# Query heads turned during the joint attention, and head squares taken from PSUM by ScalarE

## Chip, cores and metric

The kernel runs on one core of one Trainium2 chip. The metric is the device time of one execution in microseconds; the time before is the median of three executions. TensorE is called PE, VectorE DVE, ScalarE ACT, GpSimd POOL and SyncE SP, as in the profile.

## The reference, cut to what matters

The program computes two blocks in a row, in fp32. Block 1 has two layers of a hybrid attention with a gated MLP; the change doesn't touch it. Block 2 has two layers over 256 tokens and 256 context rows, 512 rows in all. A layer normalises the rows, multiplies them by one wide matrix, and splits the product into heads and features:

```python
aq, ak, av, hu, ag, hg = split_cols(p, EVEN_SPLITS)           # layer 0
q = apply_rope(rms_norm(heads(aq, N_Q_HEADS), q_norm), cos, sin)
k = apply_rope(rms_norm(heads(ak, N_KV_HEADS), k_norm), cos, sin)
y_a = global_gqa(q, k, v, k_c, v_c)
y_b = hyena_branch(hu, conv_w, conv_b, w1, b1, w2, b2, freq, w3, d_skip)
```

`rms_norm` of a head needs the sum of the squares of its 64 numbers. Layer 0 is a joint attention of 8 query heads over 2 key heads, beside a branch of long convolutions (`hu`) that begins with a three-tap convolution of each feature. Layer 1 has a windowed attention (8 query heads, 2 key heads) and a neighbourhood attention (8 and 8).

## The kernel before, in words

Every engine has its own program, written out by hand in one order; semaphores join them. All products with weights are done in three fp32r matmuls (lines 617 to 619): high by high, high by low, low by high. A weight quarter of 128x1024 is loaded to `raw`, rounded to its high half by ACT (L1343) and subtracted by DVE for the low half (L1756). There are four slots of such halves. The class `Splits` decides when ACT and DVE do a quarter: each calls `splits.due(...)` at points of its own program, and does all quarters whose slot is free by the named PSUM bank's place in PE's order. In block 2's last two slabs POOL does the low half instead (L2554).

There are 8 PSUM banks. `open_bank` takes the least recently opened one of a given set and lets PE wait until it was emptied. In block 2's attention, scores, turned probabilities and outputs use banks 0 to 4, and feature groups use `GATE_BANKS`, 5 to 7.

**Layer 0 of block 2 (stretch A, from about 1000 us).** PE projects the rows to queries (four row tiles of 512 columns, in the order 2, 3, 0, 1), then to keys and values (four tiles of 256). ACT copies every tile from its bank to SBUF (`copy_out`, L1350). On DVE `heads_norm` (L2083) waits for the copies, squares the four tiles (L2098), sums them per head in one reduction (L2100), lets ACT guess the reciprocal root, refines it, multiplies the tiles by it (L2112) and by the gain (L2118), and rotates the first two tiles. At points named in `dues` it does weight halves in between. It runs first for the queries, then for the keys, whose last step copies each key head twice (L2143).

Meanwhile PE does three of 20 feature groups (`feature_groups`, 24 matmuls of 512 columns each, in banks 5, 6 and 7). Then `turn_heads` transposes the heads (L1019, matmuls with the identity, four tiles per bank): two key banks, then four query banks, in any banks. ACT copies each bank to a high half (L1638) and DVE subtracts it for the low half (L2309), which empties the bank. DVE does these in a hand-made order with the convolutions of the first three feature groups between them (`take_features`, L2172 and L2176), each of which empties a feature bank.

Then `attention2(0, filler, 8)` runs 16 pairs of heads by row tiles, four pairs per query bank. In iteration i PE does the scores of pair i (L1055), turns the probabilities of pair i-1 (L1068), does one feature group as filler, and then the values of pair i-1 (L1092). DVE takes the two maxima (L2205, with a small step at L2207), empties the bank of the values, does the weight halves due, and the convolution of the feature group of the iteration before. ACT does the two exponentials (L1608) and the high halves due.

**Layer 1 (stretch B, from about 1360 us).** The projections follow each other: neighbourhood keys (four tiles, 2, 3, 0, 1), window keys and values (four of 256 columns), window queries (two tiles), neighbourhood queries (two), neighbourhood values (four). DVE's `heads_norm` runs for each of the first four in that order, with weight halves between its steps by `dues`. POOL adds a mask to a bias table at that time, in 16 instructions (L2541). Heads of the neighbourhood attention are already turned within the first iterations of this layer's attention, by the dictionary `late_heads` and `turn_late_heads`, in banks 7 and 6; ACT takes the high half in iteration i, DVE the low half in iteration i+1. The functions below are those of the kernel before.

Of the kernel before, what the change touches and what calls it, by code (L numbers as in the profile page):

```python
# [30 lines left out]
P = 128  # L31
# [180 lines left out]
def two_blocks(nc, A, C, out):  # L212
    ctx = ExitStack()
    with ctx:
# [361 lines left out]
        def _(pe):  # L576
# [435 lines left out]

            def turn_heads(l, j, src, chunks, tiles, per_bank, only=None):
# [8 lines left out]
            def turn_late_heads(j, b):  # L1022

                if j == 2:
                    turn_heads(1, 2, lambda c, t: nq[:, t, c * P:(c + 1) * P], 4, TILES, 2, b)
                else:
                    turn_heads(1, 3, lambda c, t: nk[:, t, c * P:(c + 1) * P], 4, T4, 1, b)

            def attention2(l, filler, per_pair):
# [68 lines left out]
                for i in range(PAIRS + 1):  # L1098
                    ended_in[(2 + l, "at")] = []
                    if i < PAIRS:  # L1100
                        scores(i)
                    if i:
                        second(2 * i - 2)
                        second(2 * i - 1)
                    if l == 1 and i in late_heads:
                        for group in late_heads[i]:
                            turn_late_heads(*group)
                    advance(filler, per_pair if i < PAIRS else 1000)
                    if i:
                        values(i - 1)  # L1110
                    ended_in[(2 + l, i)] = ended_in[(2 + l, "at")]
# [183 lines left out]
        def _(act):  # L1295
# [272 lines left out]

            def take_head_high(j, b, due=True):

                key = ("heads", 1, j, b)
                if due:
                    splits.due(*key)
                act.wait_ge(*filled(*key))
                x = (wqT, wkT, nqT, nkT)[j][0]
                if j % 2:
                    take_high(A_(x[:, b, :], bank(*key)[:, :], ACT.Copy), *key)
                else:
                    take_high(A_(x[:, 2 * b:2 * b + 2, :], bank(*key)[:, :].rearrange("p (a n) -> p a n", a=2), ACT.Copy), *key)

            def attention2(l):
# [9 lines left out]
                for i in range(PAIRS + 1):  # L1591
# [18 lines left out]
                    if i < PAIRS:  # L1610
                        splits.due("s", 2 + l, 2 * i + 1)
                    if l == 1 and i in late_heads:
                        for group in late_heads[i]:
                            take_head_high(*group, due=False)
                    for key in ended_in[(2 + l, i)]:
# [9 lines left out]
            for t in (2, 3, 0, 1):  # L1625
                copy_out(q2[:, t, :], bank("in2", 0, 0, t)[:, :], "in2", 0, 0, t)
            splits.due("in2", 0, 0, 1, ahead=1)
            heads_rsqrt(0, 0, T4 * QH)
            for t in range(T4):
                copy_out(kv2[:, t, :], bank("in2", 0, 1, t)[:, 0:256], "in2", 0, 1, t)  # L1630
# [4 lines left out]
            for j, n in ((1, KVH), (0, QH // 2)):  # L1635
                for b in range(n):
                    act.wait_ge(*filled("heads", 0, j, b))
                    take_high(A_((qT2, kT2)[j][:, 0, b, :], bank("heads", 0, j, b)[:, :], ACT.Copy), "heads", 0, j, b)  # L1638
            attention2(0)
# [51 lines left out]
            for t in (2, 3, 0, 1):  # L1691
                copy_out(nk[:, t, :], bank("in2", 1, 3, t)[:, :], "in2", 1, 3, t)
            splits.due("in2", 1, 3, 1, ahead=1)
            heads_rsqrt(1, 3, T4 * QH)
            for t in range(T4):
                copy_out(kv3[:, t, :], bank("in2", 1, 1, t)[:, 0:256], "in2", 1, 1, t)
            splits.due("in2", 1, 1, T4 - 1, ahead=1)
# [8 lines left out]
            for b in range(KVH):  # L1706
                take_head_high(1, b)
            heads_rsqrt(1, 2, TILES * QH)
            for b in range(2):
                take_head_high(0, b)  # L1710
            for t in range(T4):
# [8 lines left out]
        def _(dve):  # L1720
# [362 lines left out]
            def heads_norm(l, j, x, tiles, heads, g, rope, dup, ready, dues=()):  # L2083
# [11 lines left out]
                x3 = x.rearrange("p t (h d) -> p t h d", h=heads)  # L2095
                sq = work[:, 0:n * DH].rearrange("p (t h d) -> p t h d", t=tiles, h=heads)
# [81 lines left out]

            def take_head_low(j, b):

                key = ("heads", 1, j, b)
                dve.wait_ge(*high_done[key])
                high, low = (wqT, wkT, nqT, nkT)[j]
                if j % 2:
                    run(V.tensor_tensor(low[:, b, :], bank(*key)[:, :], high[:, b, :].bitcast(F32), ALU.subtract), emptied(*key))
                else:
                    k = slice(2 * b, 2 * b + 2)
                    run(V.tensor_tensor(low[:, k, :], bank(*key)[:, :].rearrange("p (a n) -> p a n", a=2), high[:, k, :].bitcast(F32),
                                        ALU.subtract), emptied(*key))

            def attention2(l):
# [61 lines left out]
                for i in range(PAIRS + 2):  # L2253
                    if 1 <= i <= PAIRS:
                        invert_sums(i - 1)
                    if l == 1 and i - 1 in late_heads:
                        for group in late_heads[i - 1]:
                            take_head_low(*group)
                    if i < PAIRS:
# [43 lines left out]

            def take_heads_low(*groups):

                for j, b in groups:
                    dve.wait_ge(*high_done["heads", 0, j, b])
                    x = (qT2, kT2)[j]
                    run(V.tensor_tensor(x[:, 1, b, :], bank("heads", 0, j, b)[:, :], x[:, 0, b, :].bitcast(F32), ALU.subtract),  # L2309
                        emptied("heads", 0, j, b))  # L2310

            before = ended_in[(2, "before")]
            assert len(before) == 3
# [136 lines left out]
            for b in range(KVH):  # L2450
                take_head_low(1, b)
            heads_norm(1, 2, nq, TILES, QH, 4, False, None, [("in2", 1, 2, t) for t in range(TILES)], after_nq[0:2])
            for b in range(2):
                take_head_low(0, b)
            dve.wait_ge(bias_loaded, BIASES * 16)
# [184 lines left out]
```

## Time and profile before

| | |
|---|---|
| median of three executions | 1567.66 us (1566.31 to 1568.97) |
| the profiled execution | 1568.89 us |
| its span, first to last instruction | 1567.1 us |
| busy in the span | PE 95%, DVE 62%, ACT 49%, POOL 6% |
| mean granted clock of PE | 0.984 of full speed |

A timeline row gives start, duration, engine, line, operation, the buffer written, the buffers read, shapes and count; in brackets stands how long the engine was idle just before, and what released it. Rows of the same kind that follow each other are merged, so the duration of a row with x4 is that of all four. A row of a window gives its length, then the busy time of PE, PE's weight loads, DVE, ACT and POOL with counts, then the granted clock of PE (1.00 is 2.4 GHz, 0.50 is 1.2 GHz), the share of the DMA engines and GB/s.

### The profile page before, as it was taken

To read this page: it belongs to the slowest core of one execution; us is meant where nothing else is said; L and a number is where in the kernel's file an instruction comes from. 1 tells how busy PE (TensorE), PEld (TensorE's weight loads), DVE (VectorE), ACT (ScalarE), POOL (GpSimd) and SP (SyncE) were. 2 spreads that over 40 slices of the span, in tenths; PEclk is the share of its full clock that TensorE was granted. 3 is DMA by queue.
4 is the path that set the end of the run, shared out by engine and by line. 5 is a ranking of instruction groups with operands and counts; after the bars stand their busy time and mean duration, and the time that the engine had idled before them with its cause. 6 is when DMAs were issued, how large, how long until landed. Compare 5 with 4: busy or idle time off the path is not lost.

```text
span 1567.1 us, 21532 instructions
## 1 busy us (share of the span) xinstructions
PE 1496.2 (95%) x8288; PEld 1201.6 (77%) x8288; DVE 975.9 (62%) x1759; ACT 773.7 (49%) x1301; POOL 93.8 (6%) x142
## 2 busy tenths in 40 slices
PE   7999998999999999998999999989999999989987
PEld 6887776799887787877789978767775458777866
DVE  4553456766544554455757665685579863688865
ACT  5445785455444445777355554335443102434752
POOL 6050000000000000000000000000000000032210
PEclk9999999999999999999999999999998999999989
DMA  8781334697555754242779555452221001353100
GB/s 277 255 186 64 134 108 169 207 254 203 195 184 177 277 188 135 81 135 96 227 224 245 191 185 164 128 132 64 78 85 55 13 1 54 95 156 108 55 28 28
DMA packets 183412, 220.95 MB, mean 141 GB/s; under 512 B 6587, under 2 KB 103397, under 8 KB 183312
## 3 DMA queue, kind: packets, MB, share of 16 engines
q1 hardware_dynamic: 179088, 211.65, 42.7%
q0 software_dynamic: 3184, 7.93, 2.6%
q8 instruction: 67, 1.10, 0.3%
q14 instruction: 33, 0.27, 0.1%
q10 hardware_dynamic: 1040, 0.00, 0.0%
HBM read 216.55 MB, written 3.01 MB: 140 GB/s over the span
## 4 chain that ended last, share of the span: by engine, by line
PE 71%; DVE 18%; ACT 7%; issue 3%; DMA 0%; DVEq 0%; ACTq 0%; SPq 0%
PE bank L617 19%; PE bank L619 19%; PE bank L618 19%; DVE w_low L1756 3%; ACT w_high L1343 2%; DVE arena L2158 2%; PE bank L857 1%; PE bank L1092 1%; PE bank L801 1%; PE bank L1055 1%; PE bank L698 1%; PE bank L832 1%; PE bank L634 1%; PE bank L1068 1%; DVE arena L2112 1%
## 5 line engine op out<-in xcount | busy, mean ns | idle before, releaser
L1756 DVE TENSOR_TENSOR w_low<-raw,w_high 128x1024 fp32r<-128x1024 f32 x344 | 415.0, 1213 | 339.2 <-ACT w_high L1343 333.8
L1343 ACT ACTIVATE w_high<-raw 128x1024 fp32r<-128x1024 f32 x352 | 366.4, 1046 | 335.4 <-PE bank L619 283.8
L617 PE MATMUL bank<-w_high,acts_r 128*128 128x512 f32 (+1 forms) x848 | 340.1, 401 | 14.7 <-DVE w_low L1756 7.0
L619 PE MATMUL bank<-w_high,acts_r 128*128 128x512 f32 (+1 forms) x848 | 330.9, 390 | 0.0
L618 PE MATMUL bank<-w_low,acts_r 128*128 128x512 f32 (+1 forms) x848 | 330.8, 390 | 0.0
L617 PE MATMUL bank<-acts_r,w_high 128*128 128x256 f32 (+1 forms) x736 | 230.2, 313 | 3.5 <-DVE arena L2176 2.4
L618 PE MATMUL bank<-acts_r,w_high 128*128 128x256 f32 (+1 forms) x736 | 226.6, 308 | 0.0
L619 PE MATMUL bank<-acts_r,w_low 128*128 128x256 f32 (+1 forms) x736 | 226.3, 307 | 0.0
L617 PEld LDWEIGHTS bank<-w_high,acts_r 128*128 128x128 f32 x848 | 160.9, 190 | 57.0 <-DVE w_low L1756 8.9
L619 PEld LDWEIGHTS bank<-w_high,acts_r 128*128 128x128 f32 x848 | 160.0, 189 | 36.7
L618 PEld LDWEIGHTS bank<-w_low,acts_r 128*128 128x128 f32 x848 | 160.5, 189 | 32.1
L617 PEld LDWEIGHTS bank<-acts_r,w_high 128*128 128x128 f32 x736 | 140.1, 190 | 12.5 <-issue 3.1
L619 PEld LDWEIGHTS bank<-acts_r,w_low 128*128 128x128 f32 x736 | 139.8, 190 | 7.4
L618 PEld LDWEIGHTS bank<-acts_r,w_high 128*128 128x128 f32 x736 | 140.0, 190 | 6.6
L617 PE MATMUL bank<-w_high,hidden_r 128*128 128x512 f32 (+1 forms) x304 | 118.7, 390 | 0.0
L619 PE MATMUL bank<-w_high,hidden_r 128*128 128x512 f32 (+1 forms) x304 | 118.2, 389 | 0.0
L618 PE MATMUL bank<-w_low,hidden_r 128*128 128x512 f32 (+1 forms) x304 | 118.2, 389 | 0.0
L617 PEld LDWEIGHTS bank<-w_high,hidden_r 128*128 128x128 f32 x304 | 57.0, 187 | 13.6 <-issue 0.8
L619 PEld LDWEIGHTS bank<-w_high,hidden_r 128*128 128x128 f32 x304 | 57.0, 187 | 13.2
L618 PEld LDWEIGHTS bank<-w_low,hidden_r 128*128 128x128 f32 x304 | 57.0, 188 | 12.9
L1350 ACT ACTIVATE arena<-bank 128x512 f32<-128x512 f32 (+3 forms) x98 | 45.3, 483 | 39.2 <-PE bank L832 15.3
L1597 ACT ACTIVATE arena<-bank 128x512 f32<-128x512 f32 (+1 forms) x64 | 31.6, 543 | 30.1 <-PE bank L1068 29.8
(313 smaller groups left out, 1816.4 us busy)
## 6 DMA issues: line engine op xcount, KB each, us to landing
raw<-in_w_in SPq DMA_DIRECT2D x69, 1024.0 KB, 5.2
raw<-in_w_up SPq DMA_DIRECT2D x64, 512.0 KB, 6.9
raw<-in_w_down SPq DMA_DIRECT2D x32, 1024.0 KB, 4.9
raw<-in_w_ada SPq DMA_DIRECT2D x24, 1024.0 KB, 6.8
raw<-in_w_in SPq DMA_DIRECT2D x34, 512.0 KB, 5.1
raw<-in_w_o SPq DMA_DIRECT2D x8, 1024.0 KB, 7.3
raw<-in_w_out SPq DMA_DIRECT2D x8, 1024.0 KB, 5.0
raw<-in_w_out_c SPq DMA_DIRECT2D x4, 768.0 KB, 5.2
```

The source lines that it names most:

```text
L617: mm(o, lh, rh, start=start, stop=False)
L618: mm(o, lh, rl, start=False, stop=False)
L619: return mm(o, ll, rh, start=False, stop=stop)
L634: ins = mm(o[:, c:c + P], X[:, x0 + t, k * P:(k + 1) * P], scales[:, t, 0:P], start=True, stop=True)
L698: ins = mm(o[32 * j:32 * (j + 1), :], cond[:, 4 * h + j, :], w[:, j, :], start=h == 0, stop=h == 1)
L801: ins = mm(o[:, c:c + span], head(0, hd, q), head(1, hd, slice(0, span)), start=True, stop=True)
L832: ins = tr(o[:, (b - b0) * P:(b - b0 + 1) * P], S[:, u % 2, b * P:(b + 1) * P], ident[:, :])
L1343: run(A_(high, src, ACT.Copy), (high_ready, n + 1))
L1350: run(A_(dst, src, ACT.Copy, scale=scale), emptied(*key))
L1597: run(A_(PT2[:, u % 2, 0:n], bank("p", 2 + l, u, 0)[:, 0:n], ACT.Copy), emptied("p", 2 + l, u, 0))
L1756: run(V.tensor_tensor(low, src, high.bitcast(F32), ALU.subtract), split_done(n))
L2158: run(V.reciprocal(g, g))
```

## The change

Two things change in block 2. First, before the joint attention PE turns the two key banks and one query bank only; query banks 1, 2 and 3 are turned in iterations 1, 2 and 3, in the feature groups' banks 5 to 7, between the probabilities and the filler. ACT takes their high halves at the end of the same iteration, DVE the low halves in the next, after the inverted sums. DVE does one convolution before the attention and the other two in its iteration 0, behind the maxima and the weight halves. Second, for queries and keys of layer 0, and for neighbourhood keys and window keys of layer 1, ACT reads each bank twice, once to copy and once to square it into the arena; the bank is free after the square, and DVE's norm begins with the reduction. The two other norms keep their squares on DVE.

```diff
+        squares_at = {(0, 0): 0, (1, 3): 0, (0, 1): 2048, (1, 1): 2048}
...
-        late_heads = {i: (group,) for i, group in enumerate(((2, 0), (2, 1), (3, 0), (3, 1), (3, 2), (3, 3)))}
+        late_heads = ({1: (0, 1), 2: (0, 2), 3: (0, 3)},
+                      dict(enumerate(((2, 0), (2, 1), (3, 0), (3, 1), (3, 2), (3, 3)))))
...
-                    o = open_bank("heads", l, j, b, among=ANY_BANK if only is None else GATE_BANKS[2:])
+                    o = open_bank("heads", l, j, b, among=among)
...
+            def turn_late_heads(l, j, b):
+
+                if l == 0:
+                    turn_joint_heads(j, b, GATE_BANKS)
...
-                    if l == 1 and i in late_heads:
-                        for group in late_heads[i]:
-                            turn_late_heads(*group)
+                    if i in late_heads[l]:
+                        turn_late_heads(l, *late_heads[l][i])
...
-            turn_heads(0, 1, lambda c, t: k2d[:, t, c, :], KVH, T4, 1)
-            turn_heads(0, 0, lambda c, t: q2[:, t, c * P:(c + 1) * P], 4, T4, 1)
+            for j, b in ((1, 0), (1, 1), (0, 0)):
+                turn_joint_heads(j, b, ANY_BANK)
             attention2(0, filler, 8)
...
+            def copy_and_square(dst, l, j, t, n):
+
+                key = ("in2", l, j, t)
+                splits.due(*key)
+                act.wait_ge(*filled(*key))
+                run(A_(dst, bank(*key)[:, 0:n], ACT.Copy))
+                w = n if j in (0, 3) else KVH * DH
+                at = squares_at[l, j] + t * w
+                run(A_(arena[:, at:at + w], bank(*key)[:, 0:w], ACT.Square), emptied(*key))
...
             for t in (2, 3, 0, 1):
-                copy_out(q2[:, t, :], bank("in2", 0, 0, t)[:, :], "in2", 0, 0, t)
+                copy_and_square(q2[:, t, :], 0, 0, t, GW)
...
-                for t in range(tiles):
-                    run(V.tensor_tensor(sq[:, t], x3[:, t], x3[:, t], ALU.mult))
-                run.settle()
-                run(V.tensor_reduce(nstat[:, 0, 0:n], work[:, 0:n * DH].rearrange("p (a d) -> p a d", d=DH), AX_X, ALU.add),
-                    heads_squared.by(l, j))
+                if (l, j) not in squares_at:
+                    for t in range(tiles):
+                        run(V.tensor_tensor(sq.rearrange("p (t h d) -> p t h d", t=tiles, h=heads)[:, t], x3[:, t], x3[:, t], ALU.mult))
+                    run.settle()
+                run(V.tensor_reduce(nstat[:, 0, 0:n], sq.rearrange("p (a d) -> p a d", d=DH), AX_X, ALU.add), heads_squared.by(l, j))
...
-                        for key in ended_in[(2, i - 1)] if i else ():
+                        for key in ended_in[(2, i - 1)] if i else ended_in[(2, "before")][1:]:
                             take_features(0, key)
...
-            take_heads_low((1, 0), (0, 0))
-            take_features(0, before[0])
-            take_heads_low((1, 1), (0, 1))
-            take_features(0, before[1])
-            take_heads_low((0, 2))
-            take_features(0, before[2])
-            take_heads_low((0, 3))
+            for j, b in ((1, 0), (0, 0), (1, 1)):
+                take_head_low(0, j, b)
+            take_features(0, ended_in[(2, "before")][0])
             attention2(0)
```

The other three norms named above call `copy_and_square` in the same way, and `take_head_high` and `take_head_low` get a layer argument with layer 0's copy and subtraction in them.

## Rows read from the trace of the kernel before

**Rows 1.** The page: busy share of the engines in the span.
```profile
PE 1496.2 (95%) x8288; PEld 1201.6 (77%) x8288; DVE 975.9 (62%) x1759; ACT 773.7 (49%) x1301; POOL 93.8 (6%) x142
```
**Rows 2.** Timeline of PE, stretch A.
```profile
1025.22 0.47 PE L617 MATMUL bank<-acts_r,w_high 128*128 128x512 f32 x1 [1.05 <-DVE w_low L1756]
1043.88 2.40 PE L1019 MATMUL bank<-ident,arena 128*128 128x128 f32 x20 [1.63 <-DVE arena L2143]
1048.62 0.66 PE L1019 MATMUL bank<-ident,arena 128*128 128x128 f32 x4 [2.34 <-DVE arena L2176]
1049.31 0.97 PE L1055 MATMUL bank<-keys_r,hidden_r 64*128 64x512 f32 x6
1052.64 0.79 PE L617 MATMUL bank<-acts_r,w_high 128*128 128x512 f32 x1 [2.37 <-DVE arena L2176]
...
1060.69 0.96 PE L1055 MATMUL bank<-keys_r,hidden_r 64*128 64x512 f32 x6
...
1069.45 0.62 PE L1055 MATMUL bank<-keys_r,hidden_r 64*128 64x256 f32 x6
```
**Rows 3.** Busy time and granted clock by windows, in stretch A and at layer 1's attention.
```profile
1054.00:1056.00 2.00, 2.00 (x6) 1.53 (x5) 1.97 (x6) 0.00 (x0) 0.00 (x0) 0.50 0.17 42
...
1442.00:1446.00 4.00, 3.44 (x18) 3.05 (x19) 2.93 (x14) 1.00 (x3) 0.00 (x0) 0.67 0.00 0
```
**Rows 4.** Timeline of DVE, stretch A.
```profile
1014.74 2.49 DVE L2098 TENSOR_TENSOR arena<-arena 128x512 f32<-128x512 f32 x4
...
1023.85 3.50 DVE L1756 TENSOR_TENSOR w_low<-raw,w_high 128x1024 fp32r<-128x1024 f32 x3
...
1035.96 0.89 DVE L2098 TENSOR_TENSOR arena<-arena 128x128 f32<-128x128 f32 x4
...
1046.18 0.69 DVE L2309 TENSOR_TENSOR hidden_r<-bank,hidden_r 128x512 fp32r<-128x512 f32 x1 [0.21 <-ACT hidden_r L1638]
1046.79 0.86 DVE L2172 SCALAR_TENSOR_TENSOR arena<-bank,conv_w,arena 128x255 f32<-128x255 f32 x2
...
1056.52 0.68 DVE L2205 TENSOR_REDUCE stat<-bank 128x1 f32<-128x512 f32 x1
1057.24 0.15 DVE L2207 TENSOR_SCALAR stat<-stat 128x1 f32<-128x1 f32 x1
...
1059.97 1.22 DVE L1756 TENSOR_TENSOR w_low<-raw,w_high 128x1024 fp32r<-128x1024 f32 x1 [1.79 <-ACT w_high L1343]
```
**Rows 5.** Timeline of ACT, stretch A.
```profile
1011.86 1.30 ACT L1350 ACTIVATE arena<-bank 128x512 f32<-128x512 f32 x2 [1.41 <-PE bank L619]
...
1058.89 1.05 ACT L1343 ACTIVATE w_high<-raw 128x1024 fp32r<-128x1024 f32 x1
```
**Rows 6.** Timeline of PE, stretch B.
```profile
1387.93 0.50 PE L617 MATMUL bank<-w_high,acts_r 128*128 128x512 f32 x1 [0.97 <-DVE w_low L1756]
...
1394.68 0.50 PE L617 MATMUL bank<-w_high,acts_r 128*128 128x512 f32 x1 [3.68 <-DVE w_low L1756]
...
1442.56 1.02 PE L1055 MATMUL bank<-acts_r,hidden_r 64*128 64x512 f32 x6 [2.33 <-DVE hidden_r L2188]
```
**Rows 7.** Timeline of DVE, stretch B.
```profile
1378.06 4.65 DVE L2098 TENSOR_TENSOR arena<-arena 128x512 f32<-128x512 f32 x4
...
1390.87 2.50 DVE L2112 TENSOR_TENSOR arena<-arena,nstat 128x512 f32<-128x512 f32 x4
1393.40 1.23 DVE L1756 TENSOR_TENSOR w_low<-raw,w_high 128x1024 fp32r<-128x1024 f32 x1
...
1408.30 1.23 DVE L1756 TENSOR_TENSOR w_low<-raw,w_high 128x1024 fp32r<-128x1024 f32 x1
```
**Rows 8.** POOL's mask adds in stretch B: timeline, and durations by line (min/median/max, ns).
```profile
1376.16 14.41 POOL L2541 TENSOR_TENSOR arena<-arena 128x256 f32<-128x256 f32 x16 [10.22 <-DMA arena<-const_mask_n]
...
L2541 POOL TENSOR_TENSOR arena<-arena x16: 733/742/1716, 1376.2 to 1389.8; 128x256 f32<-128x256 f32 x16
```
**Rows 9.** Timeline of ACT, stretch B.
```profile
1405.41 1.05 ACT L1343 ACTIVATE w_high<-raw 128x1024 fp32r<-128x1024 f32 x1
```

More of the change, by code:

```diff
@@ L1011, in feature_groups, with turn_heads @@
                         yield
-            def turn_heads(l, j, src, chunks, tiles, per_bank, only=None):
+            def turn_heads(l, j, src, chunks, tiles, per_bank, only=None, among=ANY_BANK):
                 pe.wait_ge(*heads_ready.at(l, j))
                 for b in range(chunks // per_bank) if only is None else (only,):
-                    o = open_bank("heads", l, j, b, among=ANY_BANK if only is None else GATE_BANKS[2:])
+                    o = open_bank("heads", l, j, b, among=among)
                     for m in range(per_bank):
@@ L1567, in take_features, with take_head_high @@
                     run(A_(dst[c // 4][:, c % 4, :], bank(*key)[:, 0:n], ACT.Exp, scale=-1.0), silu_exp.by(l, c))
-            def take_head_high(j, b, due=True):
-                key = ("heads", 1, j, b)
+            def take_head_high(l, j, b, due=True):
+                key = ("heads", l, j, b)
                 if due:
@@ L1574, in take_head_high @@
                 act.wait_ge(*filled(*key))
+                if l == 0:
+                    take_high(A_((qT2, kT2)[j][:, 0, b, :], bank(*key)[:, :], ACT.Copy), *key)
+                    return
                 x = (wqT, wkT, nqT, nkT)[j][0]
@@ L1611, in attention2 @@
                         splits.due("s", 2 + l, 2 * i + 1)
-                    if l == 1 and i in late_heads:
-                        for group in late_heads[i]:
-                            take_head_high(*group, due=False)
+                    if i in late_heads[l]:
+                        take_head_high(l, *late_heads[l][i], due=False)
                     for key in ended_in[(2 + l, i)]:
@@ L1629, in _ @@
             for t in range(T4):
-                copy_out(kv2[:, t, :], bank("in2", 0, 1, t)[:, 0:256], "in2", 0, 1, t)
+                copy_and_square(kv2[:, t, :], 0, 1, t, 2 * KVH * DH)
             splits.due("in2", 0, 1, T4 - 1, ahead=1)
@@ L1634, in _ @@
                 take_features(0, key)
[L1635 to L1638, printed above, removed]
+            for j, b in ((1, 0), (1, 1), (0, 0)):
+                take_head_high(0, j, b, due=False)
             attention2(0)
@@ L1691, in _ @@
             for t in (2, 3, 0, 1):
-                copy_out(nk[:, t, :], bank("in2", 1, 3, t)[:, :], "in2", 1, 3, t)
+                copy_and_square(nk[:, t, :], 1, 3, t, GW)
             splits.due("in2", 1, 3, 1, ahead=1)
@@ L1695, in _ @@
             for t in range(T4):
-                copy_out(kv3[:, t, :], bank("in2", 1, 1, t)[:, 0:256], "in2", 1, 1, t)
+                copy_and_square(kv3[:, t, :], 1, 1, t, 2 * KVH * DH)
             splits.due("in2", 1, 1, T4 - 1, ahead=1)
@@ L1706, in _ @@
             for b in range(KVH):
-                take_head_high(1, b)
+                take_head_high(1, 1, b)
             heads_rsqrt(1, 2, TILES * QH)
             for b in range(2):
-                take_head_high(0, b)
+                take_head_high(1, 0, b)
             for t in range(T4):
@@ L2095, in heads_norm @@
                 x3 = x.rearrange("p t (h d) -> p t h d", h=heads)
-                sq = work[:, 0:n * DH].rearrange("p (t h d) -> p t h d", t=tiles, h=heads)
-                for t in range(tiles):
-                    run(V.tensor_tensor(sq[:, t], x3[:, t], x3[:, t], ALU.mult))
-                run.settle()
-                run(V.tensor_reduce(nstat[:, 0, 0:n], work[:, 0:n * DH].rearrange("p (a d) -> p a d", d=DH), AX_X, ALU.add),
-                    heads_squared.by(l, j))
+                at = squares_at.get((l, j), 0)
+                sq = arena[:, at:at + n * DH]
+                if (l, j) not in squares_at:
[3 more added lines that the diff above has]
+                run(V.tensor_reduce(nstat[:, 0, 0:n], sq.rearrange("p (a d) -> p a d", d=DH), AX_X, ALU.add), heads_squared.by(l, j))
                 rounded(0)
@@ L2177, in take_features, with take_head_low @@
                                                in1=u[:, s, 0:SEQ - 1], op0=ALU.mult, op1=ALU.add), emptied(*key) if s else None)
-            def take_head_low(j, b):
-                key = ("heads", 1, j, b)
+            def take_head_low(l, j, b):
+                key = ("heads", l, j, b)
                 dve.wait_ge(*high_done[key])
+                if l == 0:
+                    x = (qT2, kT2)[j]
+                    run(V.tensor_tensor(x[:, 1, b, :], bank(*key)[:, :], x[:, 0, b, :].bitcast(F32), ALU.subtract), emptied(*key))
+                    return
                 high, low = (wqT, wkT, nqT, nkT)[j]
@@ L2255, in attention2 @@
                         invert_sums(i - 1)
-                    if l == 1 and i - 1 in late_heads:
-                        for group in late_heads[i - 1]:
-                            take_head_low(*group)
+                    if i - 1 in late_heads[l]:
+                        take_head_low(l, *late_heads[l][i - 1])
                     if i < PAIRS:
@@ L2302, in _ @@
             heads_norm(0, 1, kv2[:, :, 0:KVH * DH], T4, KVH, 1, True, k2d, [("in2", 0, 1, t) for t in range(T4)])
[L2304 to L2313, printed above, removed]
-            take_heads_low((1, 0), (0, 0))
-            take_features(0, before[0])
-            take_heads_low((1, 1), (0, 1))
-            take_features(0, before[1])
-            take_heads_low((0, 2))
-            take_features(0, before[2])
-            take_heads_low((0, 3))
+            for j, b in ((1, 0), (0, 0), (1, 1)):
+                take_head_low(0, j, b)
+            take_features(0, ended_in[(2, "before")][0])
             attention2(0)
```

16 lines of the change are left out of this document (10 added, 6 removed).

## The prediction

> **What bounds the kernel now.** I read the page first: PE is busy 95% of the span, DVE 62% [rows 1]. So time is won only where PE stands still or runs at the lower clock. The next views are therefore PE's own timeline, read for idle time alone, around the two stretches the change touches, and then the timelines of the engines named there as releasers.
>
> Stretch A, block 2's first layer. PE has four waits [rows 2]: 1.05 us at 1025.22 for the low half of the first feature weights, 1.63 at 1043.88 for the turned-to-be key heads (DVE's last copy of the key norm), 2.34 at 1048.62 and 2.37 at 1052.64, both for a PSUM bank that DVE's convolution (L2176) must empty. The reader should see that the last two come from one cause: six head banks opened in a row take the first feature group's bank, and the next feature group is left with the second's. The waits sum to 7.39 us. The feature group that begins at 1052.64 runs until 1060.69, 8.05 us, where the three groups before it took 1025.22 to 1042.25 (1043.88 less its wait), 5.68 each: 2.4 us more, because the granted clock is 0.50 there [rows 3], the lower level of 1.2 GHz.
>
> Stretch B, the second layer. PE waits 0.97 and 3.68 us for low halves of weights, and 2.33 for the first window heads [rows 6]. The low half at 1393.40 ends the 3.68 and is queued on DVE behind the key norm [rows 7], so here DVE sets the pace. The norm's squares took 4.65 us for four [rows 7], against 2.49 for the same four in A [rows 4]; POOL's sixteen adds were running [rows 8].
>
> **The change, part by part. A: squares.** DVE loses the four query squares, 2.49 us, and the four key squares, 0.89 [rows 4]. ACT gains eight, read from PSUM. The trace has no such Square; the nearest row is ACT's copies of the last two query tiles from the same banks, 1.30 us for both [rows 5]. Only these two tiles' squares stand ahead of DVE, which waits for them. Their ends are nothing and the removed 2.49, at which the norm would win nothing; I take a copy's price, 1.3, for its equal shape, less 0.1 for what two neighbours overlap. The query norm thus comes 1.3 earlier, and the key norm 1.3 + 0.89 = 2.2, since the key squares are done long before DVE comes to them. ACT's other squares lie under PE's filler matmuls; without that cover they would cost 1.3 us once more.
>
> **A: waits.** The three low halves at 1023.85 [rows 4] follow DVE's norm; 1.3 us earlier, the first is ready before PE asks, and 1.05 goes. PE then reaches the key heads at 1041.2, and the heads, 2.2 earlier, are ready at 1041.7: 0.5 left of 1.63. PE now turns 12 tiles there, not 20 (2.40 us [rows 2], so 1.44), and would reach the scores at 1043.1. These need the low half of query bank 0, which came at 1046.18 + 0.69 = 1046.87 [rows 4], 3.0 after the heads; the order of DVE up to it is unchanged, so 1044.7, a new wait of 1.6. The scores take 0.97 [rows 2]. The next feature group now gets the first group's bank, whose convolution stands behind one more low half (0.7) and takes two pairs of 0.86 [rows 4], less small overlaps: about 5.3 after the heads, 1047.0, a wait of 1.3. The group that began at 1052.64 begins 5.6 earlier. Of this 1.44 is given back, as 12 turns move into iterations 1 to 3. Net 4.2.
>
> **A: what is late next.** The other two convolutions now stand in DVE's iteration 0, behind two maxima of 0.68 and three weight halves of 1.22 [rows 4]. The last half needs ACT's, which came at 1058.89 + 1.05 [rows 5], 3.4 after the first maximum began at 1056.52 [rows 4]; laid so from 1047.0 it is there at 1050.4, before DVE is. End to end, with 0.15 beside each maximum for the step behind it, DVE frees the second bank at 1053.9 and the third at 1055.7. PE is through its group at 1052.7, through scores and eight turns (0.12 each) at 1054.6, and wants the banks then and, four turns later, at 1055.1: 0.6 us of new wait, bounds 0 and 2.37 (the nearest wait of this kind [rows 2]). A head's low half, 0.69, joins DVE in three iterations of 8.8 us (1060.69 to 1069.45 [rows 2]), where DVE has slack; it costs nothing, and uncovered 0.69 each.
>
> **A: clock.** PE still idles 0.5 + 1.6 + 1.3 us in about six. Whether the clock falls once more, no row decides; the ends are 0 and the whole 2.4. I take half back, 1.2, as the idle is about halved. A sums to 4.2 - 0.6 + 1.2 = 4.8.
>
> **B: squares.** DVE loses 4.65 us and starts up to 1.3 later (the same two ACT squares, behind copies of the same shape): the norm's sum comes 3.3 earlier. Behind it are small steps and four products that began at 1390.87, when POOL had just ended (1376.16 + 14.41 = 1390.57) [rows 7, 8]. Earlier, they fall under POOL's adds. Under POOL an instruction costs 4.65/4 = 1.16, free 2.49/4 = 0.62. POOL itself was stretched: its median add is 0.742 [rows 8], sixteen make 11.9, so without DVE's squares it may end up to 2.5 sooner. I put the second weight half 2.6 earlier, between 0 and 3.4. PE's two waits of 0.97 and 3.68 fall to about 2.1 together. Then the key squares go too (0.9, as in A): DVE is 3.5 ahead. The next DVE step tied to PE, the half at 1408.30 [rows 7], needs an ACT half begun at 1405.41 [rows 9], which follows PE's use of the slot; that had 1.8 us of slack and PE itself moves by 2.6 or more, so DVE's lead passes. From there the norms run back to back on DVE to the window heads, for which PE waits at 1442.56 [rows 6]. That start moves with DVE, 3.5 at best, PE waiting as before; I take 3.3, bounds 0.9 (only the key squares) and 4.8 (also the 1.3 us that 4 us at a clock of 0.67 lose there [rows 3]).
>
> **A rule weighed.** The row shows DVE's squares taking turns with POOL's adds, 1.16 us for each, not standing until POOL ended [rows 7, 8]. The Trainium skill (SBUF — State Buffer, section on the two separate sides) says the port pair that DVE and GpSimd share is an exclusive lock, held for a whole instruction, by a DVE operation with two SBUF inputs too; the loser blocks fully. Taken to mean that DVE stays out while POOL issues back to back, it would leave B 0.9 and the sum 5.7; the trace agrees with it for single instructions, and I go by the row; what the lock would do here is the first rival.
>
> **Sum.** 4.8 + 3.3 = 8.1 us. The profiled execution took 1568.89 (span 1567.1 and 1.8 around it), 1.2 above the median; it would become 1560.8. Against the median, 1567.66 - 8.1 = **1559.6**.
>
> **The rivals.** *Only A pays.* The products after the norm stay pinned to POOL's end at 1390.57, as the old start at 1390.87 hints; against it, squares did progress under POOL. B is 0.9: 1567.66 - 4.8 - 0.9 = 1562.0. Chance 0.15.
>
> *The wait moves to the gate banks.* Heads and features now share three banks in iterations 1 to 3; if ACT's third weight half comes later than I laid out, PE waits 2.37 once instead of 0.6 and the clock falls as before. A is 4.2 - 2.4 = 1.8, the sum 5.1: 1562.6. Chance 0.12.
>
> *Nothing measurable.* Both at once: 1.8 + 0.9 = 2.7, 1565.0. For it: everything won is a wait behind DVE, which keeps most of its work. Chance 0.08.
>
> *Slower.* The same three banks, but each iteration. DVE's share of an iteration is two maxima (1.4), a weight half (1.2), a convolution (1.7), the head's low half (0.7), about 5, plus the wait for ACT's half. If this wait exceeds some 4 us it passes PE's 8.8 and PE stands in all three. Three waits of 2.37 and two falls of the clock at 2.4 make 11.9 against 8.1: 1571.5. Against it: at 1059.97 the half came 1.79 after DVE was free [rows 4]. Chance 0.03.
>
> **How the numbers follow.** Forecast 0.62, the others 0.15, 0.12, 0.08, 0.03. The range 1556.0 to 1564.0: below, A without any clock fall and without the new wait (4.2 + 2.4 = 6.6) with B at 4.8 makes 11.4, and 0.3 for Squares cheaper than copies; above, the gate-bank case and 1.3 for the spread of the runs. It leaves out the last two cases and a little of the others. A measurement of this kernel tells 0.2%, about 3.1 us, from no change. Faster by more: 0.62 + 0.15 + 0.12 = 0.89; within: 0.08; slower: 0.03.
>
> **What would show it.** Right: 12 turns in a row instead of 20; PE's waits there at most 0.5, 1.6 and 1.3; the first scores near 1044.7; no PE wait over 1 us in iterations 1 to 3; squares left on DVE in two norms of six; PE's second-layer wait near 2 us instead of 3.68; the window scores near 1434.5 (4.8 + 3.3 earlier). Wrong: Squares much over 0.65 us, a PE wait over 2 us on a gate bank, DVE's products beginning just behind POOL again, or the window scores less than 6 us earlier.

## The result, and the profile after

The changed kernel took 1556.07 us, the median of four runs (1555.37 to 1557.47), against 1567.05 for the kernel before (1566.31 to 1568.97): a ratio of 0.9929, 95% interval 0.9912 to 0.9946, or 11.0 us less. The forecast was 1559.6, from a gain of 8.1. The page of the changed kernel, against [rows 1]; the profiled execution was the one of 1555.37 us:

```profile
span 1553.5 us, 21536 instructions
...
PE 1489.7 (96%) x8288; PEld 1197.0 (77%) x8288; DVE 968.2 (62%) x1743; ACT 778.2 (50%) x1317; POOL 92.4 (6%) x142
```

DVE has 16 instructions fewer and ACT 16 more, the squares; PE has as many as before and is busy 6.5 us less, while its mean granted clock rose from 0.984 to 0.990; two stretches that ran at the lower clock before and not after, shown below, account for most of that. So the time won lies in PE's waits and in its clock. The measured time lies at the lower end of the forecast range, 1556.0 to 1564.0, and two of the four runs lie below it.

**A part that is not the change's.** The two profiled spans differ by 13.6 us, more than the medians do. The first changed instruction runs after 1000 us; so the windows are read ahead of it, where both kernels issue the same work. Of the kernel before, then of the changed one:

```profile
118.00:122.00 4.00, 2.36 (x15) 1.89 (x14) 1.85 (x4) 3.40 (x7) 0.00 (x0) 1.00 0.10 38
122.00:130.00 8.00, 8.00 (x23) 5.59 (x22) 1.51 (x7) 2.08 (x4) 0.00 (x0) 0.57 0.40 131
```
```profile
118.00:122.00 4.00, 2.36 (x16) 1.85 (x14) 1.85 (x4) 3.40 (x7) 0.00 (x0) 1.00 0.13 48
122.00:130.00 8.00, 8.00 (x42) 6.04 (x41) 3.06 (x11) 3.66 (x7) 0.00 (x0) 1.00 0.40 131
```

PE stood still for the same 1.64 us in both. After it the granted clock fell to the lower level in the one execution (0.57 over the window, 23 matmuls) and stayed at 2.4 GHz in the other (42 matmuls). That is chance, worth about 3.4 us: in PE's timeline of the kernel before, the four-tile turn ahead of stretch A is this row, and in the changed kernel it begins at 1009.00 (below):

```profile
1012.37 0.60 PE L709 MATMUL bank<-ident,arena 128*128 128x128 f32 x4
```

From here on every trace is read from its own such turn, and 3.4 of the 13.6 us drop out.

**Stretch A.** The timeline of PE in the changed kernel (the bracket is the idle time just before, and what released it), against [rows 2]:

```profile
1009.00 0.60 PE L711 MATMUL bank<-ident,arena 128*128 128x128 f32 x4
...
1037.47 1.53 PE L1021 MATMUL bank<-ident,arena 128*128 128x128 f32 x12
1040.70 0.97 PE L1066 MATMUL bank<-keys_r,hidden_r 64*128 64x512 f32 x6 [1.70 <-DVE keys_r L2206]
1042.94 0.50 PE L619 MATMUL bank<-acts_r,w_high 128*128 128x512 f32 x1 [1.28 <-DVE arena L2197]
1048.73 0.97 PE L1066 MATMUL bank<-keys_r,hidden_r 64*128 64x512 f32 x6
...
1050.57 0.60 PE L1021 MATMUL bank<-ident,arena 128*128 128x128 f32 x4
1051.30 0.50 PE L619 MATMUL bank<-acts_r,w_high 128*128 128x512 f32 x1
...
1059.81 0.60 PE L1021 MATMUL bank<-ident,arena 128*128 128x128 f32 x4
1060.16 0.47 PE L619 MATMUL bank<-acts_r,w_high 128*128 128x512 f32 x1
```

Of four waits, 7.39 us, two are left, 2.98. The twelve turns at 1037.47 wait for nothing, and the filler group at 1042.94 takes 5.79 us, not 8.05. The four turns at 1050.57 do not wait for a gate bank, but the filler group behind them does, though no bracket shows it: it begins 0.73 us after the turns, where in iteration 2 it begins 0.35 after them, and DVE's last convolution below ends 0.06 before it (1050.37 + 0.87). That is a new wait of about 0.4 us; iterations 2 and 3 have none. ACT and DVE, against [rows 5] and [rows 4]:

```profile
1008.50 0.60 ACT L1564 ACTIVATE arena<-bank 128x512 f32<-128x512 f32 x1 [1.41 <-PE bank L621]
1008.99 0.59 ACT L1567 ACTIVATE arena<-bank 128x512 f32<-128x512 f32 x1
1009.47 0.61 ACT L1564 ACTIVATE arena<-bank 128x512 f32<-128x512 f32 x1
1009.94 0.62 ACT L1567 ACTIVATE arena<-bank 128x512 f32<-128x512 f32 x1
```
```profile
1012.14 2.28 DVE L2122 TENSOR_REDUCE nstat<-arena 128x32 f32<-128x2048 f32 x1
...
1030.48 0.68 DVE L2122 TENSOR_REDUCE nstat<-arena 128x8 f32<-128x512 f32 x1
...
1049.47 0.86 DVE L2193 SCALAR_TENSOR_TENSOR arena<-bank,conv_w,arena 128x255 f32<-128x255 f32 x2
1050.37 0.87 DVE L2197 SCALAR_TENSOR_TENSOR arena<-bank,conv_w,arena 128x255 f32<-128x255 f32 x2
```

The reader should see the starts of the ACT rows: 0.48 us apart. Neighbours overlap, so two copies and two Squares end 2.06 us after the first began, where the two copies of before took 1.30 [rows 5].

**Stretch B.** PE, DVE and POOL of the changed kernel, against [rows 6 to 8]:

```profile
1382.00 0.80 PE L619 MATMUL bank<-w_high,acts_r 128*128 128x512 f32 x1 [2.47 <-DVE w_low L1776]
...
1428.93 0.98 PE L1066 MATMUL bank<-acts_r,hidden_r 64*128 64x512 f32 x6 [1.36 <-DVE hidden_r L2213]
```
```profile
1368.46 2.27 DVE L2122 TENSOR_REDUCE nstat<-arena 128x32 f32<-128x2048 f32 x1
...
1375.09 0.66 DVE L1748 TENSOR_TENSOR nstat<-nstat 128x32 f32<-128x32 f32 x1
...
1377.17 3.52 DVE L2133 TENSOR_TENSOR arena<-arena,nstat 128x512 f32<-128x512 f32 x4
1380.72 1.23 DVE L1776 TENSOR_TENSOR w_low<-raw,w_high 128x1024 fp32r<-128x1024 f32 x1
...
1418.19 5.71 DVE L2133 TENSOR_TENSOR arena<-arena,nstat 128x512 f32<-128x512 f32 x2
1423.94 3.37 DVE L2139 TENSOR_TENSOR arena<-arena,head_gain 128x512 f32<-128x512 f32 x2
```
```profile
1365.86 13.08 POOL L2551 TENSOR_TENSOR arena<-arena 128x256 f32<-128x256 f32 x16 [10.17 <-DMA arena<-const_mask_n]
...
1418.14 8.02 POOL L2564 TENSOR_TENSOR w_low<-raw,w_high 128x1024 fp32r<-128x1024 f32 x3 [39.20 <-ACT w_high L1353]
```

POOL's adds are 1.33 us shorter (14.41 before). One wait of 2.47 stands for the 0.97 and 3.68 of before, and 1.36 for 2.33.

Two marks split the gain. The scores of pair 4 (the fifth of stretch A) come 73.03 us after the four-tile turn before and 66.15 after: **A is 6.88**. The first window scores come 430.19 and 419.93 after it, 10.26 in all: **B is 3.38**. The same marks of all traces, in us (the last column is the second mark less the first):

| trace | first scores | pair 4 | window scores | B's length |
|---|---|---|---|---|
| before | 36.94 | 73.03 | 430.19 | 357.16 |
| changed | 31.70 | 66.15 | 419.93 | 353.78 |
| e1 turns only | 34.61 | 70.21 | 427.24 | 357.03 |
| e2 squares, layer 0 | 34.05 | 70.11 | 427.48 | 357.37 |
| e3 squares, layer 1 | 36.95 | 73.35 | 427.39 | 354.04 |
| e4 layer 0, both | 31.71 | 67.31 | 424.48 | 357.17 |
| e5 changed again | 31.71 | 66.17 | 419.98 | 353.81 |
| e6 convolution first | 31.71 | 65.04 | 418.74 | 353.70 |
| e7 POOL held | 31.71 | 67.30 | 418.15 | 350.85 |
| e8 half earlier | 31.71 | 66.18 | 420.07 | 353.89 |
| e9 three steps | 31.71 | 65.06 | 414.97 | 349.91 |
| e10 and filler | 31.86 | 64.09 | 414.06 | 349.97 |
| e11 masks held | 31.71 | 66.17 | 422.03 | 355.86 |
| e12 three and masks | 31.72 | 65.05 | 417.02 | 351.97 |

### The profile page after: what moved, and what is told of

The parts are those of the page before. It is cut to its first block, busy times and chain, and to the rows that moved or that the text cites. A ratio compares the mean times of both kernels' runs of the same rounds, so it can differ in the third digit from the quotient of the medians.

```text
span 1553.5 us, 21536 instructions
## 1 busy us (share of the span) xinstructions
PE 1489.7 (96%) x8288; PEld 1197.0 (77%) x8288; DVE 968.2 (62%) x1743; ACT 778.2 (50%) x1317; POOL 92.4 (6%) x142
## 4 chain that ended last, share of the span: by engine, by line
PE 73%; DVE 17%; ACT 7%; issue 3%; DMA 0%; DVEq 0%; ACTq 0%; SPq 0%
PE bank L619 20%; PE bank L621 20%; PE bank L620 20%; DVE w_low L1776 3%; ACT w_high L1353 2%; DVE arena L2179 2%; PE bank L1103 1%; PE bank L859 1%; PE bank L803 1%; PE bank L700 1%; PE bank L1066 1%; PE bank L834 1%; PE bank L636 1%; PE bank L1079 1%; PE bank L808 1%
## 5 line engine op out<-in xcount | busy, mean ns | idle before, releaser
L1360 ACT ACTIVATE arena<-bank 128x512 f32<-128x512 f32 (+3 forms) x82 | 37.9, 482 | 31.5 <-PE bank L1214 13.6
```

The costliest lines, as they stand in the source:

```text
L1360: run(A_(dst, src, ACT.Copy, scale=scale), emptied(*key))
```

## The experiments

**One part at a time (e1 to e4).** e1 has the new order of turns with an empty table of squares, so that DVE squares as before:

```diff
-        squares_at = {(0, 0): 0, (1, 3): 0, (0, 1): 2048, (1, 1): 2048}
+        squares_at = {}
...
+                if (l, j) not in squares_at:
+                    run(A_(dst, bank(*key)[:, 0:n], ACT.Copy), emptied(*key))
+                    return
```

The last three lines, in `copy_and_square`, let ACT copy alone where a norm is not in the table; e2 to e4 have them too.

> The three query banks are turned inside iterations 1 to 3, and DVE squares all six norms as before. My theory: the key heads come no earlier, so PE keeps its waits of about 1.05 and 1.63 us; behind them 12 turns instead of 20, a wait of about 1.5 for query bank 0's low half, then about 1.5 for the first convolution. The filler group that began at 1052.64 begins 3.3 us earlier, of which 1.0 is given back in the turns that moved; the sum is 2.4 us if the clock falls as before and 4.8 if it stays. Forecast -2.4 us against the kernel before (about 1564.6), second layer as before. Rival, the turns alone pay: -4.8 us or more. Rival, the squares are everything: 0, because the key heads set the pace either way.

e2 and e3 have the old order of turns and two of the four squares, `{(0, 0): 0, (0, 1): 2048}` and `{(1, 3): 0, (1, 1): 2048}`:

> ACT squares the query and key norms of block 2's first layer only; all six head banks are turned in a row as before. My theory: the waits of 1.05 and 1.63 us go (DVE's key norm comes 3.0 earlier), the two waits for the convolution's banks stay near 2.3 each, and because they stand close together the clock falls as before: -2.7 us, about 1564.3. Rival, the squares are everything in this layer: -6.9 us, with no fall of the clock. Rival, the squares only lengthen the waits for banks: 0 to -1.

> ACT squares the two norms of the second layer only; the first layer is as before. My theory: the second layer is worth what it was in the changed kernel, -3.4 us, about 1563.6: second weight half 2.5 earlier, window scores 3.4 earlier. Rival, the second layer pays only because it starts from a first layer that finished earlier (queues and transfers in another phase): -1 or less.

e4 has the new order of turns and e2's two squares:

> The whole change in the first layer, and DVE's own squares in the second. My theory: -6.9 us, about 1560.1, more than the sum of the turns alone (-2.4) and the squares alone (-2.7), because only with both does the clock stay at its upper level. Rival, the parts add without the clock: -5.1 us. Rival, what the forecast said (half of the clock's 2.4 and 0.6 of new wait): -4.8 us.

Measured against 1567.93 of the kernel before: e1 1565.08 (ratio 0.9979, interval 0.9970 to 0.9989), e2 1564.24 (0.9978, 0.9968 to 0.9987), e3 1564.86 (0.9976, 0.9967 to 0.9986), e4 1561.08 (0.9957, 0.9942 to 0.9972). The marks say much the same, free of what the clock does elsewhere: at pair 4 e1 won 2.82 and e2 2.92, near the 2.4 and 2.7 expected of them (the clock fell in both: the filler group took 7.35 and 8.02 us); e3 won 3.12 between the marks, from an unchanged first layer; e4 won 5.72 at pair 4 and nothing in B, where its median won 6.85. By the marks turns and squares add up, and the second layer pays by itself. PE in e2:

```profile
1039.63 2.40 PE L1021 MATMUL bank<-ident,arena 128*128 128x128 f32 x20
1044.61 0.63 PE L1021 MATMUL bank<-ident,arena 128*128 128x128 f32 x4 [2.58 <-DVE arena L2200]
...
1048.54 0.80 PE L619 MATMUL bank<-acts_r,w_high 128*128 128x512 f32 x1 [2.35 <-DVE arena L2200]
```

The squares take the waits for halves and key heads; only the turns take those for the convolution's banks. But what I had put on record for e4, that with both parts the clock stays up, did not hold in its trace. The windows of e4 over the two waits and the group behind them, then the same two of the changed kernel:

```profile
1039.04:1044.52 5.48, 2.50 (x20) 1.83 (x19) 3.69 (x8) 2.24 (x4) 0.00 (x0) 1.00 0.00 0
1044.52:1051.04 6.52, 6.52 (x21) 5.18 (x22) 6.42 (x11) 2.50 (x5) 0.00 (x0) 0.74 0.21 55
```
```profile
1037.47:1042.94 5.47, 2.50 (x19) 1.83 (x18) 3.69 (x8) 2.24 (x4) 0.00 (x0) 1.00 0.00 0
1042.94:1048.73 5.79, 5.79 (x24) 4.44 (x24) 5.69 (x10) 2.51 (x5) 0.00 (x0) 1.00 0.09 22
```

Same instructions, PE busy 2.50 us of some 5.5 in both, and the clock behind it is 0.74 in one and 1.00 in the other. The group itself takes 7.34 us, from its start to the next scores, against 5.79: the fall costs 1.55. PE then comes to the gate bank later and no longer waits for it (iteration 1 lasts 9.19 us against 9.60), so 1.16 is left at pair 4 (67.31 against 66.15).

**The changed kernel again (e5).** No edit.

> The changed kernel once more, unchanged, with a second trace. Measured apart, its parts came to -6.85 us (first layer) and -3.07 (second layer) by the medians. Theory: the parts add up, about -9.9, and the first layer's waits are the same 1.70 and 1.28 us again; whether the clock falls behind them may differ from run to run, since it fell in the run with the first layer alone (pair-4 scores 1.16 us later) and not in the first trace of the changed kernel, with the same waits. Rival: the first measurement (-10.98) caught a kernel that never falls there, and it comes again within 0.5 us. Rival: the forecast's -8.1 was right and the first runs flattered.

1557.46 against 1568.36 (0.9933, 0.9920 to 0.9945), 10.9 us less: the first measurement did not flatter. Every mark is within 0.05 of the first trace's, the clock in A again at its upper level. Six traces have the same pair of waits in A (the changed kernel, e4, e5, e7, e8, e11); the clock fell behind them in two, e4 and e7.

**The wait that is left in A (e6).** One call moved on DVE:

```diff
+            take_features(0, ended_in[(2, "before")][0])
             for j, b in ((1, 0), (0, 0), (1, 1)):
                 take_head_low(0, j, b)
-            take_features(0, ended_in[(2, "before")][0])
```

> The changed kernel with one step of DVE moved: the first feature group's convolution goes ahead of the three low halves of the head banks, into the time in which DVE stands idle for ACT (1.59 us). Theory, PE's 1.28 us wait is that convolution standing behind the low halves, and the scores' 1.70 is DVE and ACT's latency: the 1.28 goes, the 1.70 stays within 0.4, the scores and filler behind come 1.3 us earlier, so -1.3 us against the changed kernel (about -11.2 against the kernel before), or up to 2.5 where the clock would have fallen. Rival, the wait moves into the scores (low halves 1.7 later): 0.

1554.62 (0.9919, 0.9905 to 0.9932). In its trace the scores' wait stands, and behind it only the wait for a gate bank in iteration 1:

```profile
1043.05 0.96 PE L1066 MATMUL bank<-keys_r,hidden_r 64*128 64x512 f32 x6 [1.71 <-DVE keys_r L2206]
...
1052.52 0.50 PE L619 MATMUL bank<-acts_r,w_high 128*128 128x512 f32 x1 [0.36 <-DVE arena L2197]
```

The 1.28 is gone, and some 0.2 of it comes back at the gate bank: pair 4 comes 1.13 earlier than in e5, the window scores 1.24. The medians differ by 2.8, more than the trace accounts for; I read the marks. The convolution cost the scores nothing, as DVE had been idle for ACT there.

**DVE beside POOL (e7).** POOL's low halves wait for the window query heads:

```diff
                 src, high, low = raw_quarter(n)
+                if q == 0:
+                    pool.wait_ge(*emptied("heads", 1, 0, 1))
                 pool.wait_ge(high_ready, n + 1)
```

> The changed kernel with POOL's low halves of the last weights (8.02 us for three, beginning at 1418.14) held until DVE has emptied the window query banks. Theory, POOL's long instructions lock DVE out: the four products of DVE's natural query norm, 5.71 + 3.37 us in the changed kernel's trace, take 1.3 + 1.3 once POOL is still, the window heads' low half comes 6.5 us earlier on DVE, and PE's wait of 1.36 us for it goes; the time falls by 1.4 us, 2 with a clock that stays up. Rival, those products are slow for a reason of their own: still about 9 us, no gain. Rival, the held halves are late for PE: 0.5 to 3 us of new wait at their first use and a slower kernel.

1554.40 (0.9914, 0.9900 to 0.9927). DVE in e7, against the last two DVE rows of the changed kernel above:

```profile
1424.10 1.29 DVE L2133 TENSOR_TENSOR arena<-arena,nstat 128x512 f32<-128x512 f32 x2
1425.43 1.29 DVE L2139 TENSOR_TENSOR arena<-arena,head_gain 128x512 f32<-128x512 f32 x2
```

9.08 us became 2.58: POOL was the whole cause. PE has no wait for the window heads and none for the held halves, and B is 2.96 shorter than in e5, against 1.4 to 2 expected; the fall of the clock that e5 has behind its wait at the second half (0.57 in one window of 3 us) isn't in this trace, though PE waited 2.53 there. This trace did fall at 122 us and in A (pair 4 at 67.30), so that its span, 1554.6, flatters nothing.

**The second half earlier (e8).** On DVE, ahead of the norm's products:

```diff
                 run(V.tensor_tensor(y, y, t_, ALU.mult))
                 run.settle()
+                if (l, j) == (1, 3):
+                    rounded(1)
                 for t in range(tiles):
```

> The changed kernel with DVE's second weight half in the second layer ahead of the four products of the norm instead of behind them. Theory, the half waits for nothing but its place on DVE: it comes 2 us earlier, PE's wait of 2.47 us falls to 0.5 or less, but the window scores do not move, because DVE's chain of norms up to them is as long as before: 0 to -0.5 us at the end, with PE's wait there longer by 2. Rival, PE's wait sets the second layer: -2 us, -4 where the clock then stays up.

1557.77 (0.9931, 0.9918 to 0.9945), no change. PE's wait at the second half fell to 1.10, and the clock stayed up behind it; but:

```profile
1431.04 0.97 PE L1066 MATMUL bank<-acts_r,hidden_r 64*128 64x512 f32 x6 [3.80 <-DVE hidden_r L2215]
```

3.80 us stand where 1.36 stood, and the window scores come at 420.07, as in e5. In the changed kernel the end of B is set by DVE's chain of norms, and PE's waits ahead of it are only where PE spends the time.

**The three together (e9).** The edits of e6, e7 and e8:

> The changed kernel with all three moves of the last runs: first convolution ahead of the low halves, POOL's last low halves held, second weight half ahead of the products. Alone they gave, by the medians, -2.8, -3.1 and +0.3 us against the changed kernel's 1557.5, by their traces -1.2, -2.9 and 0. Theory, the third now pays because DVE's chain, freed of POOL, no longer ends last at the window scores (it stood 3.6 us ahead of PE there): PE's wait in the second layer falls to about 1.1 and all of it reaches the end: -1.2 - 2.9 - 1.4 = -5.5, about 1552. Rival, the third stays worth nothing: -4.1, with PE's wait for the window heads back at 1 us or more.

1551.19 against 1567.21 (0.9896, 0.9883 to 0.9910): it beats both kernels, the changed one by some 5 us. The window scores come 5.01 earlier than in e5 (5.5 expected). The half that was worth nothing by itself now seems worth most of a microsecond: B is 349.91, against 350.85 with POOL held alone, one trace each. PE waits 1.06 for the half and not at all for the window heads.

**Covering the rest of A's wait (e10).** On top of e9, two filler steps ahead of the first scores, six behind, and the convolutions ahead of DVE's weight halves in iteration 0:

```diff
+            advance(filler, 2)
             attention2(0, filler, 8)
...
-                    advance(filler, per_pair if i < PAIRS else 1000)
+                    advance(filler, (per_pair if i or l else 6) if i < PAIRS else 1000)
...
+                        if i == 0:
+                            finish_gates(i)
                         splits.due("s", 2 + l, 2 * i + 1)
-                        finish_gates(i)
+                        if i:
+                            finish_gates(i)
```

> The same with two of the eight filler steps of the first iteration between the head turns and the first scores, and the two other convolutions on DVE ahead of its weight halves. Theory, the 1.70 us for which PE waits for query bank 0's low half is latency that 1.42 us of filler covers: the wait falls to about 0.3 and iteration 1 starts 1.4 us earlier; the gate banks are then asked for sooner, and up to 0.5 comes back as a wait there: -1 us against the run before. Rival, the forecast's gate-bank wait appears in full (1 us or more in iteration 1): 0.

1550.97 (0.9896, 0.9882 to 0.9909). The scores' wait is gone, and in iteration 1 PE waits 0.66 for a gate bank, the wait that the prediction had feared (0.35 in e9):

```profile
1051.01 0.50 PE L619 MATMUL bank<-acts_r,w_high 128*128 128x512 f32 x1 [0.66 <-DVE arena L2200]
```

Pair 4 comes 0.97 earlier than in e9 and the window scores 0.91; the medians are 0.2 apart, so at the end nothing can be told from none.

**The mask adds (e11, e12).** POOL's sixteen adds held until the second layer's keys are normalised; e11 is the changed kernel with this line, e12 is e9 with it:

```diff
+            pool.wait_ge(*heads_ready.at(1, 1))
             pool.wait_ge(bias_loaded, BIASES * 16)
```

> The changed kernel with POOL's sixteen mask adds held until DVE has normalised the second layer's keys, 25 us later. It shows what the adds cost the key-query norm. Theory, DVE's five small steps fall from 0.67 to 0.2 us each and its four products from 3.5 to 2.5, the second weight half comes about 2 us earlier and PE's 2.47 falls to 0.5 or less; but the adds then stand on the next norm, and DVE's chain to the window scores is no shorter: 0 to +1.6 us at the end. Rival, the adds held the whole second layer back (only the first layer pays, in the forecast's words): -2 us or better.

> The three moves together with the held mask adds. Theory, as in the run with the three moves DVE has some 3.6 us to spare at the window scores, which takes what the adds cost the next norm, and PE's rest of about 1.1 us before the second weight half goes: -1 against the three moves. Rival, the adds cost more than DVE has to spare: PE waits for the window heads again, 0 to +2.

e11 1557.76 (0.9940, 0.9927 to 0.9952), e12 1553.87 (0.9923, 0.9909 to 0.9936). DVE in e11, the query-key norm without POOL and then the next one under it, and POOL:

```profile
1376.65 0.19 DVE L1748 TENSOR_TENSOR nstat<-nstat 128x32 f32<-128x32 f32 x1
...
1377.32 2.49 DVE L2133 TENSOR_TENSOR arena<-arena,nstat 128x512 f32<-128x512 f32 x4
1379.85 1.22 DVE L1776 TENSOR_TENSOR w_low<-raw,w_high 128x1024 fp32r<-128x1024 f32 x1
...
1403.17 0.67 DVE L1748 TENSOR_TENSOR nstat<-nstat 128x16 f32<-128x16 f32 x1
```
```profile
1393.86 16.00 POOL L2552 TENSOR_TENSOR arena<-arena 128x256 f32<-128x256 f32 x16 [35.15 <-DVE arena L2164]
```

The small steps fell from 0.66 to 0.19 us, the products from 3.52 to 2.49, and no wait for the second half is left; so far as expected. The price is higher than the 0 to 1.6 expected of e11: the window scores come 2.05 later, in e11 against e5 as in e12 against e9. By the medians e11 is hardly told from e5, and e12 is 2.7 behind e9. For e12 I had expected 1 us less; DVE had spare time at the window scores, but I overlooked an earlier tie. PE's turns of the window queries need the norm that the adds now stretch; in e12:

```profile
1415.41 1.06 PE L1021 MATMUL bank<-ident,arena 128*128 128x128 f32 x8 [2.77 <-issue]
```

The trace names no releaser; DVE's timeline has the last step of that norm end 0.1 us before the turns, in e12 as in e11 (1417.85 and 1417.96 there, with the same 2.77). That this norm is the cause of the 2.77 is read from this and not tried by itself.

## Why the prediction was right, and where it was wrong

**Right: the mechanism, and the waits that are left.** Forecast for stretch A were waits of at most 0.5, 1.6 and 1.3 us; measured were 0, 1.70 and 1.28. That the second is the latency from turns to low half and the third the convolution behind it, e10 and e6 showed by removing each.

**Right: stretch B.** 3.3 forecast, 3.38 measured, 3.12 with B's squares alone. The second half came 2.43 earlier beyond A (1393.40 - 1012.37 against 1380.72 - 1009.00, less 6.88), where the step said 2.6; PE's two waits became 2.47, where it said 2.1; window scores 1.36 for 2.33. What the step called "the norms run back to back on DVE to the window heads" is e8's result. What it took as given was the length of that chain: 2.96 us of B still hung on POOL's low halves beside its last norm (e7).

**Right: the rule weighed.** "Taken to mean that DVE stays out while POOL issues back to back", B would have been 0.9. DVE went on working between POOL's adds, 0.66 us for a step that takes 0.19 alone. Beside POOL's long instructions the same sharing is dear: e7's 9.08 against 2.58, for four products beside three halves of 2.67. The Trainium skill (SBUF — State Buffer, section on the two separate sides) has the lock held for an instruction; the traces agree, with DVE getting about one instruction in for each of POOL's.

**Wrong: the size of A, 4.8 for 6.88, by the terms of its sum.** By start times A has three pieces. The filler group behind the first scores begins 6.33 us earlier (1052.64 - 1012.37 = 40.27 against 1042.94 - 1009.00 = 33.94), where the forecast had 5.6; the group is 2.26 shorter (8.05 less 5.79), where it had 1.2; iterations 1 to 3 are 1.71 longer (26.42 against 24.71), where it had 1.44 and 0.6. Together they are 6.88.

- "I take half back, 1.2", of the clock's 2.4, is the term that failed most: 2.26 came back, and as much in the changed kernel's second trace. Two things were off. A fall behind the shorter waits costs the group 1.55, not 2.4 (e4), and it came in two of the six traces with these waits, not in half. By these the expected loss is 0.5, where 1.2 was charged. That neither trace of the changed kernel itself fell is partly luck.
- "Net 4.2" was 5.0: 6.33, less 1.3 for the turns moved into the iterations. The key heads came 3.0 us earlier, not 2.2. The two Squares cost 0.76 us behind the copies (2.06 - 1.30), not the 1.2 taken from the copies' price, so the query norm came 1.7 earlier, not 1.3 (the sum began 3.64 us behind ACT's first copy; the squares before it ended 1014.74 + 2.49 - 1011.86 = 5.37 behind it). Most of the rest is DVE's stand ahead of the weight half before the key norm, 0.47 us at 1034.82 before and 0.12 at 1029.33 after, which the forecast did not count.
- "0.6 us of new wait" for the gate banks was about right: some 0.4, in iteration 1. It grows where PE asks sooner, as e6 and e10 show with 0.36 and 0.66 in their brackets.

So the clock is 1.1 of the 2.1 by which A was short, the net term 0.8 and the gate bank 0.2. A even passed the 6.6 of the range's best case, which counted the whole clock but the same net 4.2. What is left between the marks' 10.26 and the medians' 11.0 is smaller than what a chance fall of the clock makes in one run, and was not settled. Of the rivals, the one in which only A pays fell by B's 3.38, those with waits of 2.37 at the gate banks by the 0.4 that was found there in one iteration, and the one with nothing measurable by both.

## What to carry to other kernels

A wait that ends on a slower engine is moved by what that engine has queued ahead, so look first for an instruction behind which it stands for no reason: one call put ahead of three (e6), one wait on POOL (e7). Then take the waits in the order in which the chain binds: the earlier half was worth nothing until POOL was out of the way (e8, e9). Split a difference of two traces at the first changed instruction, since a part of it may be the clock's. And read start times as well as the waits that a view lists: the 0.4 us at the gate bank stood in no bracket.

## What was not expected of the hardware

The granted clock fell or stayed behind waits that were the same in length and place: at 122 us (0.57 or 1.00, 3.4 us) and in A (0.74 or 1.00, 1.55 us). So one trace doesn't price a fall.

POOL's adds do not slow every DVE instruction. The sum over the squares took 2.27 us under them and 2.28 with POOL still (1368.46 and 1012.14), while the steps on 32 columns beside it went from 0.19 to 0.66 and POOL's sixteen adds from 13.08 to 16.00 us in e11, where more of DVE's work ran beside them.

Squares and copies of 128 x 512 from PSUM, alternating on ACT, start 0.48 us apart though each row shows 0.60: a price from a sum of two rows counts the overlap only once.
